# Hybrid decoder layer on 8 cores: sigmoids as hyperbolic tangents, one root for two items, casts on GpSimd, and the second convolution of an item finished in the next step

### What does this kernel compute?

```python
hb, hc, hh, u, gc, gr = jnp.split(rms_norm(x, g[0]) @ w_in, cuts, axis=-1)
ya, new_a = causal_dwconv(hc * hh, buf_a, conv_a_w)        # width 3
y_conv = (hb * ya) @ w_conv_out
uc, new_b = causal_dwconv(u, buf_b, conv_b_w)              # width 4
uc = uc + conv_b_b
# rg_lru:
r = sigmoid(uc @ w_a + b_a)                                # 16 blocks of 64 x 64
i = sigmoid(uc @ w_x + b_x)
log_a = -8.0 * r * softplus(-lam)
a = exp(log_a); mult = sqrt(-expm1(2.0 * log_a))
h[t] = a[t] * h[t-1] + mult[t] * i[t] * uc[t]              # scan over time
y_rnn = hseq @ w_rnn_out
z = sigmoid(gc) * y_conv + sigmoid(gr) * y_rnn
x = x + rms_norm(z @ w_mix_out, g[1])
...
```

### Which lines change?

A sigmoid, three ScalarE instructions before (exp, ln, exp), becomes one tanh of half the argument; the 1+ and the factors of one half go into VectorE instructions and into scales. The root, ln and exp before, becomes one Sqrt instruction over the buffers of two items, in every second step. The bf16 casts of uc (VectorE before) and of the scan's output (ScalarE before) go to GpSimd. The first tap of the width-3 convolution goes from VectorE to ScalarE. From step 7 on, the rest of that convolution and the product with hb, which frees the bank of hb, stand in the step of the next item, behind the scan; the scan comes one step later. The scan writes over its own operand `a`.

```diff
-        for i in range(n + 3):
+        for i in range(n + 4):
             if i < TWO_G:
                 s.append(("halo", items[i][0], l, items[i][1]))
             if TWO_G <= i + 1 < n:
                 s.append(("halo", items[i + 1][0], l, items[i + 1][1]))
+            scans = []
+            if 3 <= i < n + 3:
+                scans.append(("scan", items[i - 3][0], l, items[i - 3][1]))
             if 2 <= i < n + 2:
-                s.append(("scan", *items[i - 2][:1], l, items[i - 2][1]))
+                scans.append(("iu", items[i - 2][0], l, items[i - 2][1]))
+            if i < TWO_G:
+                s += scans
             if i < n:
                 s.append(("proj", items[i][0], l, items[i][1]))
+            if i >= TWO_G:
+                s += scans
+            if i < TWO_G:
+                s.append(("ya", items[i][0], l, items[i][1]))
+            if TWO_G < i <= n:
+                s.append(("ya", items[i - 1][0], l, items[i - 1][1]))
             if i == n:
                 s += [("gg", a, l, 0), ("gg", a, l, 1)]
             if 1 <= i < n + 1:
                 s.append(("gate", items[i - 1][0], l, items[i - 1][1]))
-            if i >= 3:
-                s.append(("hsb", items[i - 3][0], l, items[i - 3][1]))
+            if i >= 2 and i % 2 == 0 and i < n + 1:
+                s.append(("root", items[i - 2][0], l, items[i - 2][1]))
+            if i >= 4:
+                s.append(("hsb", items[i - 4][0], l, items[i - 4][1]))
...
+            elif k == "ya":
...
+                act.wait_ge("dve_did", "G", t, l, c)
+                self.wait_free(act, "ya", t, l, c)
+                self.act_do(a.activation(out=self.slot("ya", t, l, c)[:, 0:T].rearrange("p (s t) -> p s t", s=nseq),
+                                         in_=self.G3(t, l, c)[:, :, 2:2 + L], func=AF.Copy,
+                                         scale=self.vcol("caw", 3 * l + 2, c)), "ya2", t, l, c)
+            elif k == "root":
                 _, t, l, c = step
                 T = self.size(t)[0]
...
+                act.wait_ge("act_did", "a2e", t, l, c + 1)
+                a2 = self.m[:, 4:6, 0:T]
+                self.act_do(a.activation(out=a2, in_=a2, func=AF.Sqrt, scale=-0.25, bias=self.cst[:, 2:3]), "a2", t, l, c)
...
-    def act_sigm(self, key, place, bias):
+    def act_tanh(self, key, bank, place, bias, *e):
...
-        self.act_do(a.activation(out=dst, in_=bk, func=AF.Exp, scale=-1.0, bias=bias), "e" + key[0], *e)
...
-        self.act_do(a.activation(out=dst, in_=dst, func=AF.Ln, bias=self.cst[:, 1:2]), "l" + key[0], *e)
...
-        self.act_do(a.activation(out=dst, in_=dst, func=AF.Exp, scale=-1.0), *key)
+        self.act_do(act.eng.activation(out=self.slot(place, *e)[:, 0:T], in_=self.bank(bank, *e)[:, 0:T], func=AF.Tanh,
+                                       scale=0.5, bias=bias), key, *e)
...
+        self.act_tanh("r", "ga", "a2", der[:, c, 4 * l:4 * l + 1], *e)
+        self.act_tanh("i", "gx", "ti", der[:, c, 4 * l + 1:4 * l + 2], *e)
         act.wait_ge("act_did", "r", *e)
         self.wait_free(act, "a", *e)
...
+        self.act_do(a.activation(out=aa, in_=a2, func=AF.Exp, scale=der[:, c, 4 * l + 2:4 * l + 3],
+                                 bias=der[:, c, 4 * l + 2:4 * l + 3]), "a", *e)
+        act.wait_ge("act_did", "a", *e)
+        self.act_do(a.activation(out=a2, in_=a2, func=AF.Exp, scale=der[:, c, 4 * l + 3:4 * l + 4],
+                                 bias=der[:, c, 4 * l + 3:4 * l + 4]), "a2e", *e)
...
+            elif k == "iu":
...
+                self.dve_do(v.scalar_tensor_tensor(out=uc, in0=ti, scalar=1.0, in1=uc, op0=ALU.add, op1=ALU.mult),
+                            "iu1", t, l, c)
...
-        self.dve_do(v.tensor_copy(out=self.ucb[:, self.P.at[("ucb",) + e][1], 0:T], in_=self.slot("uc", *e)[:, 0:T]),
-                    "ucb", *e)
...
+    def dve_ya(self, t, l, c):
...
+        dve.wait_ge("act_did", "ya2", *e)
         dve.wait_ge("pool_did", "halA", *e)
         for k in (1, 0):
...
@@ -1539,19 +1563,27 @@
             elif k == "proj":
+                _, t, l, c = step
+                T = self.size(t)[0]
                 self.weight_loads(idx)
+                pool.wait_ge("dve_did", "uc", t, l, c)
+                self.wait_free(pool, "ucb", t, l, c)
+                self.pool_do(e.tensor_copy(out=self.ucb[:, self.P.at[("ucb",) + step[1:]][1], 0:T],
+                                           in_=self.slot("uc", t, l, c)[:, 0:T]), "ucb", t, l, c)
...
+                self.wait_free(pool, "hsb", t, l, c)
+                self.pool_do(e.tensor_copy(out=self.R(t)[:, 8 + c, 0:T], in_=hs), "hsb", t, l, c)
```

More of the change, by code:

```diff
@@ L159, in __init__ @@
         self.ones = sb("ones", [128, 128], BF16)
-        self.cst = sb("cst", [128, 2])
+        self.cst = sb("cst", [128, 3])
         self.vec = sb("vec", [128, NCH, NVEC])
@@ L528, in plan_places @@
                 P.take(("G",) + e, [T[2] if i < TWO_G or i % 2 == 1 else T[9]], [("dve_did", "ya0") + e, ("pool_did", "carA") + e])
-                P.take(("uc",) + e, [T[3 + i % 3]], [scan])
+                P.take(("uc",) + e, [T[3 + i % 3] if i < TWO_G else T[(8, 3, 4, 5)[(i - TWO_G) % 4]]], [scan])
                 P.take(("hcs",) + e, [T[6]], [("dve_did", "G") + e])
@@ L536, in plan_places @@
                 i = self.P.at[("item",) + e]
-                for name, bk, end in (("ga", banks[6], "er"), ("gx", banks[7], "ei")):
+                for name, bk, end in (("ga", banks[6], "r"), ("gx", banks[7], "i")):
                     if bk in P.pinned:
@@ L541, in plan_places @@
                         P.take((name,) + e, [bk], [("act_did", end) + e])
-                P.take(("tr",) + e, [M[0]], [("act_did", "a2e") + e])
-                P.take(("ti",) + e, [M[1]], [("dve_did", "iu1") + e])
-                P.take(("a",) + e, [M[2 + i % 2]], [("dve_did", "hs") + e])
+                P.take(("ti",) + e, [M[i % 2]], [("dve_did", "iu1") + e])
+                P.take(("a",) + e, [M[(2, 3, 6, 7)[i % 4]]], [("pool_did", "hsb") + e, ("pool_did", "carH") + e])
                 P.take(("a2",) + e, [M[4 + i % 2]], [("dve_did", "iu") + e])
[L546 to L549, removed]
             elif k == "hsb":
@@ L554, in plan_places @@
                 e = step[1:]
-                P.rotate(("gc",) + e, "bank", banks, [("act_did", "egc") + e])
-                P.rotate(("gr",) + e, "bank", banks, [("act_did", "egr") + e])
+                P.rotate(("gc",) + e, "bank", banks, [("act_did", "gc") + e])
+                P.rotate(("gr",) + e, "bank", banks, [("act_did", "gr") + e])
                 s4 = ((0, 1), (2, 6), (7, 5), (3, 4))[nz % 4]
@@ L569, in plan_places @@
                 if c == 0:
-                    P.rotate(("nb", t, l, n), "bank", banks, [("act_did", "ln", t, l, n)], pin=True)
+                    P.rotate(("nb", t, l, n), "bank", banks[:6] if n == 5 else banks, [("act_did", "ln", t, l, n)],
+                             pin=True)
                 P.rotate(("mb", t, l, n, c), "bank", banks, [("act_did", "sq", t, l, n, c)])
@@ L587, in plan_places @@
                 if c == 0:
-                    P.rotate(("nb", t, l, n), "bank", banks[:6] if mixing else banks, [("act_did", "ln", t, l, n)],
+                    P.rotate(("nb", t, l, n), "bank", banks[:6] if mixing or n == 0 else banks, [("act_did", "ln", t, l, n)],
                              pin=True)
@@ L763, in tensor_program @@
                 _, t, l, c = step
-                pe.wait_ge("act_did", "hsb", t, l, NCH - 1)
+                pe.wait_ge("pool_did", "hsb", t, l, NCH - 1)
                 self.pe_group(("yr", t, l, c), W_RO + c // 2, c % 2, t, l, self.R(t)[:, 8:16])
@@ L872, in pe_gate @@
         T = self.size(t)[0]
-        pe.wait_ge("dve_did", "ucb", t, l, c)
+        pe.wait_ge("pool_did", "ucb", t, l, c)
         pe.wait_ge("bd_in", l)
@@ L1023, in scalar_program @@
                 self.act_gate(*step[1:])
-            elif k == "hsb":
+            elif k == "ya":
+                _, t, l, c = step
+                T, nseq, L = self.size(t)
+                act.wait_ge("dve_did", "G", t, l, c)
[4 more added lines that the diff above has]
+            elif k == "root":
                 _, t, l, c = step
                 T = self.size(t)[0]
-                act.wait_ge("dve_did", "hs", t, l, c)
-                self.wait_free(act, "hsb", t, l, c)
-                self.act_do(a.copy(out=self.R(t)[:, 8 + c, 0:T], in_=self.slot("hs", t, l, c)[:, 0:T]), "hsb", t, l, c)
+                act.wait_ge("act_did", "a2e", t, l, c + 1)
+                a2 = self.m[:, 4:6, 0:T]
+                self.act_do(a.activation(out=a2, in_=a2, func=AF.Sqrt, scale=-0.25, bias=self.cst[:, 2:3]), "a2", t, l, c)
+                self.C.mark("act_did", "a2", t, l, c + 1)
             elif k == "gg":
-                self.act_sigm(("gc",) + step[1:], "tgc", 0.0)
-                self.act_sigm(("gr",) + step[1:], "tgr", 0.0)
+                self.act_tanh("gc", "gc", "tgc", 0.0, *step[1:])
```

(78 more changed lines are left out.)

### What did one profiled run look like?

How to read it: one execution, slowest core, us unless ns; L and a number is a source line. 1 busy time by engine, 2 the same in 40 slices (tenths; PEclk the granted TensorE clock), 3 DMA queues, 4 the chain that set the end, 5 groups by cost and what they waited for, 6 DMA issues and landing times.

```text
span 3194.9 us, 46396 instructions; the slowest of 8 cores (3141.5 to 3194.9 us)
## 1 busy us (share of the span) xinstructions
PE 2693.7 (84%) x14434; PEld 1296.6 (41%) x14696; DVE 1713.0 (54%) x3091; ACT 1702.1 (53%) x3289; POOL 329.1 (10%) x843
## 2 busy tenths in 40 slices
PE   5777977899978897899966879778998789779997
PEld 2333434344433343355533445333443334334443
DVE  5883337454288437465257843555635852646513
ACT  5885554543379655532247875554425975554121
POOL 1210000011111100000101100000111111000000
PEclk9888988999989999999988989999999999999887
DMA  6314532189942752145852224234997246313453
GB/s 139 54 27 109 132 81 46 27 138 162 174 128 55 130 96 44 27 86 111 173 119 67 54 58 77 37 58 69 146 174 187 53 82 123 53 27 54 67 97 88
DMA packets 80944, 290.04 MB, mean 91 GB/s; under 512 B 9664, under 2 KB 17984, under 8 KB 78016
## 3 DMA queue, kind: packets, MB, share of 16 engines
q0 software_dynamic: 62640, 227.60, 41.7%
q1 hardware_dynamic: 18064, 59.45, 5.5%
HBM read 485.44 MB, written 29.15 MB: 161 GB/s over the span
## 4 chain that ended last, share of the span: by engine, by line
PE 60%; ACT 13%; DVE 13%; issue 7%; DMA 5%; DVEq 0%; ACTq 0%; POOL 0%; SPq 0%; POOLq 0%
PE ps L811 38%; PE ps L910 10%; PE ps L897 6%; PE ps L823 3%; DVE sb_m L1458 2%; DMA sb_sK<-ck 2%; DMA sb_wring<-w 2%; DVE sb_T L1392 2%; DVE sb_T L1412 2%; ACT sb_m L1157 2%; ACT sb_m L1155 1%; PE ps L959 1%; DVE sb_xB L1471 1%; ACT sb_m L1178 1%; DMA sb_xB<-xp 1%
## 5 line engine op out<-in xcount | busy, mean ns | idle before, releaser
L811 PE MATMUL ps<-sb_xnA,sb_wring 128*128 128x512 bf16 x3116 | 753.3, 397 | 79.9 <-DMA sb_wring<-w 29.2
L811 PE MATMUL ps<-sb_xnB,sb_wring 128*128 128x512 bf16 x3130 | 724.6, 386 | 20.9 <-DVE sb_RA L1417 16.5
L811 PEld LDWEIGHTS ps<-sb_xnA,sb_wring 128*128 128x128 bf16 x3200 | 317.4, 101 | 477.0 <-issue 163.4
L811 PEld LDWEIGHTS ps<-sb_xnB,sb_wring 128*128 128x128 bf16 x3200 | 313.6, 99 | 402.7 <-issue 62.7
L1579 POOL DMA_DIRECT2D sb_wring<-w x368 | 194.8, 534 | 1962.3 <-PE ps L811 972.4
L1458 DVE SCALAR_TENSOR_TENSOR sb_m<-sb_m,sb_vec,sb_T 128x512 f32<-128x512 f32 x192 | 143.1, 745 | 383.2 <-ACT sb_T L1221 334.1
L1188 ACT COPY sb_m<-ps 128x512 f32<-128x512 f32 x192 | 112.5, 586 | 391.9 <-PE ps L910 245.0
L1074 ACT ACTIVATE sb_T<-sb_T 128x512 f32<-128x512 f32 (+1 forms) x220 | 124.3, 565 | 351.3 <-DVE sb_T L1519 350.9
L823 PE MATMUL ps<-sb_sq,sb_ones 128*128 128x512 bf16 x371 | 137.2, 408 | 147.7 <-ACT sb_sq L1199 99.0
L1522 DVE TENSOR_TENSOR sb_T<-ps,sb_T 128x512 f32<-128x512 f32 x176 | 121.6, 691 | 147.5 <-PE ps L811 140.4
L1392 DVE SCALAR_TENSOR_TENSOR sb_T<-sb_T,sb_vec 128x512 f32<-128x512 f32 (+1 forms) x240 | 159.7, 665 | 73.7 <-ACT sb_T L1130 57.0
(11 more groups left out here) (172 smaller groups left out, 3832.0 us busy)
## 6 DMA issues: line engine op xcount, KB each, us to landing
sb_wring<-w POOLq DMA_DIRECT2D x368, 512.0 KB, 8.0
sb_sK<-ck POOLq DMA_DIRECT2D x32, 512.0 KB, 12.6
sb_sV<-cv POOLq DMA_DIRECT2D x32, 512.0 KB, 10.1
sb_xA<-xp SPq DMA_DIRECT2D x2, 2048.0 KB, 10.6
sb_xB<-xp SPq DMA_DIRECT2D x2, 2048.0 KB, 19.1
sb_m<-xp SPq DMA_DIRECT2D x2, 2048.0 KB, 9.7
xscr<-sb_xA SPq DMA_DIRECT2D x8, 512.0 KB, 10.0
xscr<-sb_xB SPq DMA_DIRECT2D x8, 512.0 KB, 2.7
```

The costliest lines, as they stand in the source:

```text
L811: mm = pe.eng.matmul(bk[:, 0:T], w[:, k, half * 128:(half + 1) * 128], src[:, k, 0:T], start=(k == 0), stop=(k == NCH - 1))
```

### How long did it take before?

| | before |
|---|---|
| measured time, median | 3171.53 us |
| the profiled execution's own time | 3196.39 us |
| its span, slowest core | 3194.9 us |
| PE (TensorE matmul) busy | 2693.7 us, 84% |
| DVE (VectorE) busy | 1713.0 us, 54% |
| ACT (ScalarE) busy | 1702.1 us, 53% |
| POOL (GpSimd) busy | 329.1 us, 10% |
| mean granted TensorE clock, by core | 0.929 to 0.942 |

### Did it help?

The kernel now needs 3.2% more time.

The changed kernel is slower: 1.032 times the time of before (95% interval 1.0289 to 1.0351). In three of its five runs one die was held at a lower clock, and so the median of the five, 3355.49 us, says little; the two others took 3271.07 and 3279.81 us, beside 3175.03 us as the median of before in the same comparison. The profiled execution took 3279.81 us, against 3196.39 us for that of before, which is itself 21 us above its kernel's median.

What follows compares the result with a forecast made beforehand. The item loop was taken as bound by a ring of waits, 22.3 us for two items, 11.2 each instead of 9.5: some 100 us lost, about 30 given back, so 3240 us expected, range 3120 to 3310.

Steps and rivals of the forecast that it cites:

- Where the time goes: Loop over items: no engine full; of 50 us PE busy 40.5, DVE 44.2, ACT 45.4; waits between engines set the item.
- a ring from the bank of hb: Item loop: hb's bank, freed a step later, closes a chain of waits over two steps; 11.2 us an item, not 9.5.
- about 100 was forecast: Item loop: 64 items of 512 tokens and 16 small ones lose some 100 us in all.
- The ring's length: Two items in the loop: 5.9 + 2.9 + 4 + 1.2 + 8.3 = 22.3 us, 11.2 each instead of 9.5.
- The root "with its loads": ScalarE in every second step of the item loop: the root and its table loads, about 4 us of the 22.3.
- TensorE's part: Item loop: hc, hh and hb products (5.34 us) and the gate pair (0.6), 5.9 us of the 22.3.
- The two tables: ScalarE in the item loop: each root comes with two table loads of 1.28 us.
- The size: Whole kernel: 3240 us expected, range 3120 to 3310; slower than before had chance 0.67.
- the 30 us to be given back: Less pressure from ScalarE on leftovers and shorter ends of the loops return about 30 us of the some 100 lost.
- The other side: Item loop: better overlap or no root table loads; VectorE alone sets 8.4 us an item, kernel 3100 us; faster had chance 0.27.

### Why was the prediction right?

**Main cause.** The loop over items became a ring of waits, by two parts of the change. The Sqrt needs a table of its own on ScalarE, so two loads of 1.28 us stand around each root: 40 ahead of the roots and 46 ahead of tanh, of which none and 8 were left when the root's function was an exponential. And the second convolution with the product hb, now in the next item's step, holds a PSUM bank and a halo buffer for longer. With the whole change the kernel took 1.032 times the time of before; with the root's function replaced by an exponential, which takes the loads away, 1.0132; with the convolution back in its own step, 1.0136; with both, 0.9891. The pair together is worth 4.3 points, or 136 us of 3175, while one at a time gives 1.9 and 1.8: each hides a part of the other. The rest of the change, the casts on GpSimd among it, gains 1.1 points. In the ring TensorE's granted clock was lower too, on every core, and its products longer; how much of the 136 us that is was not measured apart.

**Where the time goes: right.** The prediction said that the item loop has no full engine and that a ring from the bank of hb over TensorE's products, the gates, the root, the next u and the taps would set it. In the trace after the change TensorE waits for VectorE's last product of each step, and VectorE for ScalarE's first tap: the idle time before the taps rose from 73.7 to 228.6 us. The loops grew from 738.9 to 828.5 us, 89.6 us, where about 100 was forecast.

**The ring's length: right in sum, partly by luck.** It said 22.3 us for two items instead of 19.0, or 11.2 us each. Over the last eight steps of the two loops of 16 items, on all eight cores, a step took 9.5 us before and 11.3 us after. But two terms of the sum were wrong, in opposite directions, and largely cancelled. A pair of steps in the trace after, 23.2 us from 2607.75 to 2630.95, is made of 2.45 us for the load and the root, 1.3 for copy and first tap, 8.1 for VectorE, 8.4 for TensorE's products and gate pair, and 2.95 for two tanh and two exponentials. The root "with its loads" had been put at about 4 us: only the load ahead of it lies on the ring, while the load ahead of the next tanh runs (from 2615.26 to 2616.54) while VectorE still works and TensorE waits for it. And TensorE's part had been put at 5.9 us, at full clock: the clock was put at nothing, and here it added 2.7 us. On the core and loop with the highest mean granted clock in the last eight steps, 0.92, a step took 10.9 us, and 11.8 us on the one with the lowest, 0.82; before, the clock was 1.00 in these steps. With the convolution in its own step the second load does lie in the chain, one in each step: the steps take 9.4 and 10.6 us with the loads, 8.1 and 9.5 without.

**The two tables: right.** That the root would bring a load before and one behind it was assumed, as no row of before showed a Sqrt. The profile after has 40 loads before roots and 46 before tanh, of 1283 ns each. The Trainium skill, ScalarE: Activation LUTs, section "Table sets: the hidden batching unit", puts exp and tanh in one set and sqrt in another; the trace agrees, with a load at every change between them and none between tanh and exp.

**The size: a term missed.** 3240 us was forecast, and the kernel took 3271 and 3280. The step that failed is the 30 us to be given back by less pressure on leftovers and by shorter ends of the loops. Outside the loops, the span of the slowest core shrank by 89.6 - 83.4 = 6 us, and on the mean of the eight cores not at all: the loops took 736 us before and 822 after, and the rest 2435 us both times.

**A link that was missed.** The prediction held that the late convolution matters by its bank alone. Giving hb banks of its own brought the kernel only from 1.032 to 1.027, and, without the loads, from 1.0132 to 1.0043. The rest is in GpSimd's queue: the copy of the next halo waits for the convolution, with the weight loads behind it, and TensorE was seen idle for 6.83 us for weights. In the kernel with banks of its own for hb and without the loads, moving the copy behind the weight loads brought 1.0043 down to 0.9919.

**The casts on GpSimd are not the cause.** In the trace after the change the cast of uc starts at 2607.98 and lasts 0.61 us, and TensorE's gate pair in that step starts at 2613.78, behind its own products. Both kernels that came out below the time of before, 0.9891 and 0.9919 times, have all these casts in them.

**The other side.** The prediction also named a way to 3100 us: no table loads at the root, or engines that overlap better than the ring says, with VectorE alone setting the item at 8.4 us. It did not come as the change stood. With the loads and the late convolution both away the kernel reached 3138 us: the direction was right, and even then the steps took 8.1 and 9.5 us instead of 8.4 each.

### What carries over to other kernels?

When several engines go round one loop, and none is full, count the ring and not the work: follow the longest chain of waits from a buffer's last reader to the same point one or two steps later. An instruction that is moved later holds every buffer it reads, and whatever stands behind the next writer of each in an in-order queue (here GpSimd's weight loads) moves later with it. If TensorE is one of the engines in the ring, its waits can cost clock as well as time. A single instruction from another ScalarE table, here once in two items, brought two loads, and what each cost depended on what the other engines were doing meanwhile.

### What did the runs show of the hardware?

A table load did not run ahead of the wait of the instruction that it serves. In the changed kernel the load before tanh at 2615.26 came after 2.82 us in which ScalarE was idle, waiting for VectorE to free tanh's buffer (L1455), and tanh began only 1.3 us after that wait had ended; the 46 loads at this line had 84.3 us of idle time ahead of them, 64.3 of it for that reason. The loop's cost of a switch was close to the load itself: an exponential ended at 2607.67 (2606.86 + 0.81), and the root began at 2609.05, 1.38 us later. The Trainium skill, ScalarE: Activation LUTs, section "What ACT_TABLE_LOAD costs", gives about 1283 ns for the load and about 2.66 us for a switch with its drain; the load's length agrees with the trace, the sum does not appear here, and the measurement decides.

TensorE's clock fell where its waits grew. After 2.01 us of idle time 24 matmuls took 5.34 us; after 3.51 us of idle time, one step later, they took 8.02 us. The granted clock in both stretches, and at the end of the second (length, PE, PEld, DVE, ACT, POOL, clock):

```profile
2608.60:2613.90 5.30, 5.24 (x24) 2.46 (x26) 2.17 (x3) 3.83 (x6) 1.13 (x5) 1.00 0.04 7
2619.60:2625.00 5.40, 5.38 (x13) 1.89 (x14) 2.25 (x3) 2.19 (x4) 1.07 (x5) 0.50 0.00 2
2625.10:2627.60 2.50, 2.50 (x13) 1.17 (x12) 1.41 (x3) 0.00 (x0) 0.00 (x0) 1.00 0.00 0
```

That is 2.4 GHz, then 1.2 GHz, then 2.4 again, and in the ring this adds 2.7 us to a pair of items. The length of one wait does not decide it: at the same place of the loop, behind the same 3.51 us of idle time, two other cores did their 24 matmuls in 5.34 us. Over the last eight steps of the loops of 16 items the mean granted clock of a core was 1.00 before and 0.82 to 0.92 after; with the convolution back in its own step and the root's loads away it was 0.98 to 1.00 again.

Instructions of GpSimd and VectorE took longer where they ran at the same time. In the kernel without loads and with the convolution in its own step:

```profile
2540.32 0.61 POOL L1586 CAST sb_RB<-sb_m 128x512 bf16<-128x512 f32 x1
2540.44 1.57 DVE L1473 TENSOR_TENSOR_SCAN sb_m<-sb_m,sb_carH,sb_T 128x512 f32<-128x512 f32 x1
2540.88 1.11 POOL L1660 COPY sb_carB<-sb_T 128x3 f32<-128x3 f32 x1
```

In the changed kernel a scan stands alone, GpSimd having been idle for 8.95 us when it starts its next copy:

```profile
2615.29 1.28 DVE L1473 TENSOR_TENSOR_SCAN sb_m<-sb_m,sb_carH,sb_T 128x512 f32<-128x512 f32 x1
...
2618.80 0.19 POOL L1650 COPY sb_T<-sb_carA 128x2 f32<-128x2 f32 x1 [8.95 <-DVE sb_T L1439]
```

The scan takes 1.57 us beside GpSimd's work, and 1.28 us alone; GpSimd's copy of three columns takes 1.11 us, and 0.19 us at 2609.22 in the changed kernel. The Trainium skill, GPSIMD Engine Reference, section "1. Specifications", says that GpSimd shares its SBUF interfaces with VectorE and that they contend when a VectorE instruction has two inputs in SBUF; this instruction has two, and the rows agree. The 0.3 us did not decide the outcome, since this kernel is faster than before.
